# Expert rows added into residual rows in DRAM at every step, instead of gathered per token at the end

### Which function is being tuned?

```python
def layer_forward(x, c, ...):
    ...
    x = x + g_a * (mix @ w_out)
    h2 = modulate(rms_norm(x, norm2_g), sh_m, sc_m)
    x = x + g_m * hmoe(h2, w_rg, b_rg, w_re, b_re, w_eg, w_eu, w_ed)
    ...
def hmoe(h, ...):
    ...
    for e in range(N_EXPERTS):
        a = jax.nn.silu(h @ w_eg[e]) * (h @ w_eu[e])
        out = out + gates[..., e:e + 1].astype(h.dtype) * (a @ w_ed[e])
    return out
...
y_prompt = rms_norm(xp, final_norm_g)
y_sample = rms_norm(xs, final_norm_g)
```

### Which lines change?

The residual rows of the 1024 prompt tokens are stored in a DRAM tensor during the out projection, and its rows for the 32 sample tokens and 64 spare rows are set to zero. At every step two indexed transfers with addition, one for each block of 64 rows, add `y_rows` to the rows of their tokens; each waits until the one before has landed, since both blocks can hold the same token. Slots that hold no token, and blocks that no step owns, go to the spare rows. `h2` rows move up by one, with a row of zeros in front. The tail reads one row per token with plain transfers from SyncE, and the sums in the tail, on TensorE and VectorE, are gone but for the sample tile. The gathers of a step, the weight loads and the matmuls of the steps are as before.

```diff
             for p, i in enumerate(OUT_ORDER):
...
                 sp.dma_start(x_again[0:rows(i), p % 2, :], x_dram(i)).then_inc(s_x[p % 2], 16)
+                if p >= 2:
+                    store_x1(p - 2)
+            store_x1(TILES - 2)
...
             load_down(0, 1, NE - 1, {})
             load_down(0, 0, 0, {})
+            store_x1(TILES - 1)
             sp.wait_ge(s_routed, EXPERTS_KNOWN)
...
+            sp.wait_ge(s_down, STEPS)
+            sp.wait_ge(s_y_added, 32 * STEPS)
+            for i in TAIL_ORDER:
+                sp.dma_start(y_a[0:rows(i), i, :], y_dram[i * P:i * P + rows(i), :]).then_inc(s_yp[i], 16)
...
             pool.wait_ge(s_h2d[1], 16 * 4)
+            pool.wait_ge(s_zero_rows, 16 * (2 + BLK // NS))
+            pool.wait_ge(s_y_init, 16 * NT)
...
                 if j >= GATHERED_BEFORE:
-                    stored = j - GATHERED_BEFORE
-                    pool.wait_ge(s_y_rows, stored + 1)
-                    pool.dma_start(y_of_slot[stored * P:(stored + 1) * P, :], y_rows[:, stored % 2, :]).then_inc(s_ys[stored % 2], 16)
-            pool.wait_ge(s_ys[0], 16 * (STEPS // 2))
-            pool.wait_ge(s_ys[1], 16 * (STEPS // 2))
-            pool.wait_ge(s_routed, SLOTS_KNOWN)
-            for i in TAIL_ORDER:
-                r = rows(i)
-                for n, y in enumerate((y_a, y_b)):
-                    at_pair = slot_i[0:r, n * TILES + i:n * TILES + i + 1]
-                    pool.indirect_dma_start(y[0:r, i, :], None, y_of_slot, bass.IndirectOffsetOnAxis(at_pair, axis=0)).then_inc(s_yp[i], 16)
+                    done = j - GATHERED_BEFORE
+                    pool.wait_ge(s_y_rows, done + 1)
+                    if done == 0:
+                        pool.wait_ge(s_routed, ROWS_KNOWN)
+                    for half in range(2):
+                        if done + half >= 1:
+                            pool.wait_ge(s_y_added, 16 * (2 * done + half))
+                        to_rows = bass.IndirectOffsetOnAxis(to_row_i[:, half, done:done + 1], axis=0)
+                        pool.indirect_dma_start(y_dram, to_rows, y_rows[BLK * half:BLK * (half + 1), done % 2, :], None,
+                                                compute_op=ALU.add).then_inc(s_y_added, 16)
...
             def keep_y(j):
...
                 if j >= 2:
-                    dve.wait_ge(s_ys[u], 16 * (j // 2))
+                    dve.wait_ge(s_y_added, 32 * (j - 1))
```

More of the change, by code:

```diff
@@ L46 @@
 FAR = 2 * BLOCKS
-SLOTS = BLOCKS * BLK
 EPS = 1e-6
@@ L78, in constants @@
     block_shift = -BLK * np.array([1 + j // 2 if j % 2 == 0 and half == 1 else STREAM + 1 for half in range(2) for j in range(STEPS)])
+    block_own = BLK * np.array([0 if j % 2 == 0 else STREAM * (1 + half) + j // 2 for half in range(2) for j in range(STEPS)])
     parts = {
@@ L93, in constants @@
         "block_shift": np.broadcast_to(block_shift[None, :], (P, BLOCKS)),
+        "block_own": np.broadcast_to(block_own[None, :], (P, BLOCKS)),
         "block_cols": np.pad(np.stack([block_cap, block_shift], axis=1), ((0, P - BLOCKS), (0, 0))),
-        "token_no": (P * np.arange(TILES)[None, :] + s) * (P * np.arange(TILES)[None, :] + s < TOK),
+        "token_no": (P * np.arange(TILES)[None, :] + s + 1) * (P * np.arange(TILES)[None, :] + s < TOK),
+        "spare_row": TOK + 1 + s % BLK,
         "place_no": np.broadcast_to(np.arange(BLK)[None, :], (P, BLK)),
@@ L157, in hybrid_decoder_step @@
     m_dram = nc.dram_tensor("adaln_rows", (1 + NSEQ, 6 * D), F32, kind="Internal").ap()
-    h2_dram = nc.dram_tensor("h2_rows", (TOK, D), F32, kind="Internal").ap()
-    y_of_slot = nc.dram_tensor("y_of_slot", (SLOTS, D), F32, kind="Internal").ap()
+    h2_dram = nc.dram_tensor("h2_rows", (1 + TOK, D), F32, kind="Internal").ap()
+    y_dram = nc.dram_tensor("y_rows_of_tokens", (TOK + BLK, D), F32, kind="Internal").ap()
     with ExitStack() as ctx:
@@ L383, in hybrid_decoder_step @@
         ones16 = at16(R0 + 1536, P)
-        row_of_slot = at(R0 + 1618, 2 * TILES)
         pair_low_i = at(R0 + 2086, 2 * TILES).bitcast(I32)
@@ L388, in hybrid_decoder_step @@
         ended = at(R0 + 2070, NE)
+        ids_f = at(R0 + 2110, 2, STEPS)
+        spare_f = at(R0 + 2158, 2, STEPS)
+        is_own = at(R0 + 936, 2, STEPS, r=BLK)
         expert_f = at(R0 + 2240, 2, STEPS)
@@ L392, in hybrid_decoder_step @@
         assert X_SLOT + 2 * D <= G
-        slot_i = sb("slot_i", [P, 2 * TILES], I32)
+        to_row_i = sb("to_row_i", [BLK, 2, STEPS], I32)
         expert_i = sb("expert_i", [1, 2, STEPS], I32)
@@ L504, in hybrid_decoder_step @@
         s_routed = sem("s_routed")
-        PICKED, GROUPS_CENTRED, EXPERTS_ENDED, TOKENS_MARKED, EXPERTS_KNOWN, WEIGHTS_MARKED, SLOTS_KNOWN = 1, 2, 3, 4, 5, 6, 7
+        PICKED, GROUPS_CENTRED, EXPERTS_ENDED, TOKENS_MARKED, EXPERTS_KNOWN, WEIGHTS_MARKED, ROWS_KNOWN = 1, 2, 3, 4, 5, 6, 7
         s_ranks = sem("s_ranks")
@@ L521, in hybrid_decoder_step @@
         s_y_rstd = sem("s_y_rstd")
-        s_ys = sems("s_y_stored", 2)
+        s_y_init = sem("s_y_rows_initialised")
+        s_zero_rows = sem("s_zero_rows_stored")
+        s_y_added = sem("s_y_added_to_rows")
         s_far = sems("s_far_pages", RING)
@@ L528, in hybrid_decoder_step @@
         s_yp = sems("s_y_of_tile", TILES)
[L529 to L532, removed]
+        TAIL_ORDER = (0, NT, *range(1, NT))
         s_yout = sem("s_y_out")
@@ L686, in _, with store_x1 @@
             sp.dma_start(b_route[:, N_GROUPS:20], a["b_route_expert"].to_broadcast([P, NE])).then_inc(s_w_route_loaded, 16)
+            def store_x1(p):
+                i = OUT_ORDER[p]
+                sp.wait_ge(s_x1, 2 * (p + 1))
+                if i < NT:
+                    sp.dma_start(y_dram[i * P:(i + 1) * P, :], x1[:, i, :]).then_inc(s_y_init, 16)
             for p, i in enumerate(OUT_ORDER):
@@ L864, in _ @@
             pool.tensor_copy(token16, K("token_no")).then_inc(s_pool_steps, 1)
+            zeros = x_slot[0:NS, 0, :]
+            own.wait(own.did(pool.memset(zeros, 0.0)))
+            pool.dma_start(h2_dram[0:1, :], zeros[0:1, :]).then_inc(s_zero_rows, 16)
+            for n in range(1 + BLK // NS):
+                pool.dma_start(y_dram[SEQ + n * NS:SEQ + (n + 1) * NS, :], zeros).then_inc(s_zero_rows, 16)
             for p, i in enumerate(OUT_ORDER):
                 pool.wait_ge(s_h2, 2 * (p + 1))
-                pool.dma_start(h2_dram[i * P:i * P + rows(i), :], h2[0:rows(i), p % 2, :]).then_inc(s_h2d[p % 2], 16)
+                pool.dma_start(h2_dram[1 + i * P:1 + i * P + rows(i), :], h2[0:rows(i), p % 2, :]).then_inc(s_h2d[p % 2], 16)
             pool.wait_ge(s_logits, TILES)
@@ L886, in _ @@
                 if j >= GATHERED_BEFORE:
-                    stored = j - GATHERED_BEFORE
-                    pool.wait_ge(s_y_rows, stored + 1)
-                    pool.dma_start(y_of_slot[stored * P:(stored + 1) * P, :], y_rows[:, stored % 2, :]).then_inc(s_ys[stored % 2], 16)
-            pool.wait_ge(s_ys[0], 16 * (STEPS // 2))
-            pool.wait_ge(s_ys[1], 16 * (STEPS // 2))
-            pool.wait_ge(s_routed, SLOTS_KNOWN)
-            for i in TAIL_ORDER:
-                r = rows(i)
-                for n, y in enumerate((y_a, y_b)):
-                    at_pair = slot_i[0:r, n * TILES + i:n * TILES + i + 1]
-                    pool.indirect_dma_start(y[0:r, i, :], None, y_of_slot, bass.IndirectOffsetOnAxis(at_pair, axis=0)).then_inc(s_yp[i], 16)
+                    done = j - GATHERED_BEFORE
[8 more added lines that the diff above has]
+                                                compute_op=ALU.add).then_inc(s_y_added, 16)
+            pool.wait_ge(s_y_added, 32 * STEPS)
             pool.wait_ge(s_out_a, 16 * 6)
@@ L1477, in _, with of_slots @@
             half_rows = lambda half: slice(BLK * half, BLK * (half + 1))
-            def of_slots(to, low, table, tiles):
+            def of_slots(to, low, table, tiles, halves_to=((0, 0), (1, 1))):
                 pairs_of = [(n * TILES + i, rows(i)) for n in range(2) for i in tiles]
-                for half in range(2):
+                for half, at_rows in halves_to:
                     for m, r in pairs_of:
-                        mm = pe.matmul(psum[half_rows(half), to[0], to[1]:to[1] + STEPS], low[0:r, m, :], table[0:r, m, half * STEPS:(half + 1) * STEPS],
+                        mm = pe.matmul(psum[half_rows(at_rows), to[0], to[1]:to[1] + STEPS], low[0:r, m, :], table[0:r, m, half * STEPS:(half + 1) * STEPS],
                                        start=(m == pairs_of[0][0]), stop=(m == pairs_of[-1][0]))
@@ L1489, in _ @@
             of_slots((2, 0), slot_low, slot_token, range(TILES)).then_inc(s_ids_turned, 1)
+            of_slots((4, 0), slot_low, slot_token, range(TILES), ((1, 0),)).then_inc(s_ids_turned, 1)
             def turn_x(j):
@@ L1549, in _ @@
                 if j == 1:
-                    pe.wait_ge(s_ids_known, 2)
+                    pe.wait_ge(s_ids_known, 3)
                 turn_hid(j)
```

(38 more changed lines are left out.)

### What does the profiler show before the change?

One profiled execution on the slowest core, in us unless ns is written; L12 is line 12 of the kernel. 1 busy time (PEld: TensorE's weight loads), 2 busy tenths in 40 slices (PEclk: granted clock), 3 DMA queues, 4 the chain that ended last, 5 costly groups with the idle time before them and its releaser, 6 DMA issues. The chain is left out here.

```text
span 1131.5 us, 15113 instructions
## 1 busy us (share of the span) xinstructions
PE 1054.8 (93%) x4912; PEld 484.1 (43%) x4912; DVE 609.3 (54%) x1344; ACT 420.8 (37%) x956; POOL 122.7 (11%) x196
## 2 busy tenths in 40 slices
PE   5899989999999998979999999988999999999945
PEld 2564433344455445644444444444333333333312
DVE  2500799999899999767675343344132232232246
ACT  5421853540595623666776222121111111111113
POOL 0302000000000031330000000011011111111042
PEclk9999999999999997799999999989899999999988
DMA  9703516620500040653000121147579496478248
GB/s 340 245 9 96 224 45 257 223 78 0 112 1 1 1 129 26 186 163 79 1 1 24 50 78 52 68 188 309 216 270 396 176 410 232 176 275 317 88 169 328
DMA packets 72565, 170.83 MB, mean 151 GB/s; under 512 B 26567, under 2 KB 43063, under 8 KB 62121
## 3 DMA queue, kind: packets, MB, share of 16 engines
q1 hardware_dynamic: 57996, 122.79, 30.7%
q0 software_dynamic: 14496, 47.12, 11.5%
HBM read 237.20 MB, written 23.91 MB: 231 GB/s over the span
## 5 line engine op out<-in xcount | busy, mean ns | idle before, releaser
L1509 PE MATMUL psum<-mem 128*64 128x512 f32 x768 | 172.1, 601 | 3.7 <-DMA mem<-in_w_exp_up 2.6
L1009 PE MATMUL psum<-mem 128*128 128x512 f32 (+1 forms) x384 | 147.8, 541 | 1.4 <-DVE mem L2074 0.8
L1029 PE MATMUL psum<-mem 128*128 128x512 f32 x320 | 140.7, 595 | 0.0
L1398 PE MATMUL psum<-mem 128*128 128x512 f32 x256 | 113.1, 595 | 0.7 <-issue 0.7
L1009 PEld LDWEIGHTS psum<-mem 128*128 128x128 f32 x384 | 71.7, 190 | 68.9 <-issue 58.8
L1509 PEld LDWEIGHTS psum<-mem 128*64 128x64 f32 x768 | 53.8, 138 | 103.9 <-issue 100.0
L1029 PEld LDWEIGHTS psum<-mem 128*128 128x128 f32 x320 | 59.9, 190 | 77.6 <-issue 76.3
L1533 PE MATMUL psum<-mem 128*64 128x512 f32 x384 | 87.6, 598 | 2.4 <-DVE mem L2607 2.4
L2615 DVE TENSOR_TENSOR mem<-psum,mem 128x256 f32<-128x256 f32 x24 | 10.2, 424 | 143.2 <-ACT mem L2014 143.2
L2170 DVE TENSOR_SCALAR_CACHE_REDUCE marks<-mem,top_try_low 128x384 uint16<-128x384 uint16 (+2 forms) x96 | 84.5, 942 | 0.6
L2605 DVE SCALAR_TENSOR_TENSOR mem<-psum,mem 128x1024 f32<-128x1024 f32 x24 | 30.8, 1284 | 90.8 <-PE psum L1533 90.8
(11 more groups left out here) (409 smaller groups left out, 1395.3 us busy)
## 6 DMA issues: line engine op xcount, KB each, us to landing
mem<-in_w_exp_gate SPq DMA_DIRECT2D x48, 1024.0 KB
mem<-in_w_exp_up SPq DMA_DIRECT2D x48, 1024.0 KB
mem<-in_w_exp_down SPq DMA_DIRECT2D x48, 1024.0 KB
mem<-in_w_ada SPq DMA_DIRECT2D x24, 1024.0 KB, 15.0
y_of_slot<-mem POOLq DMA_DIRECT2D x24, 512.0 KB, 4.1
mem<-in_x_prompt SPq DMA_DIRECT2D x16, 512.0 KB, 4.6
mem<-in_w_in SPq DMA_DIRECT2D x3, 2048.0 KB, 7.6
h_rows<-mem POOLq DMA_DIRECT2D x8, 512.0 KB, 2.9
```

What stands on the lines that cost most here:

```text
L1009: mm = pe.matmul(bank[0:rows(i), 0:width], h_t[:, k, cols(i)], w[:, k, 0:width], start=(k == 0), stop=(k == KT - 1))
L1029: mm = pe.matmul(bank[:, 0:n_t], w[:, k, c0:c0 + P], h_t[:, k, t0:t0 + n_t], start=(k == 0), stop=(k == KT - 1))
L1398: mm = pe.matmul(psum[0:r, 2 * (p % 2) + c, :], mix_t[:, k, cols(i)], w_out[:, k, c * 512:(c + 1) * 512], start=(k == 0), stop=(k == KT - 1))
L1509: mm = pe.matmul(psum[half_rows(half), 2 + u, :].rearrange("p (n f) -> p n f", n=2), x_slot_t[:, u, k, half_rows(half)], gate_up_w[2 * u + ...
```

### What were the times without the change?

| | |
|---|---|
| time, median of 3 runs | 1132.53 us (1132.12 to 1135.09) |
| span of the profiled execution | 1131.5 us |
| TensorE (PE) busy | 1054.8 us, 93% |
| VectorE (DVE) busy | 609.3 us, 54% |
| ScalarE (ACT) busy | 420.8 us, 37% |
| GpSimd (POOL) busy | 122.7 us, 11% |
| first gather of expert rows issued | 773.27 us |
| last expert rows' store issued | 1084.57 us |

### Faster or slower?

New time over old: 1.0244, so slower.

The changed kernel takes 1160.01 us (median of 4 runs, 1158.28 to 1161.23) against 1132.32 us before (4 runs): a ratio of 1.0244, 95% interval 1.0227 to 1.0261. It is slower by 27.7 us. The profiled execution spans 1157.9 us, 26.4 us more than before.

What follows compares the result with a forecast made beforehand. TensorE's 12.12 us period was taken to bound the expert steps, GpSimd's serial indexed reads the tail. From 1131.5, less 11.5 for the earlier end, plus 2 at the front, came 1122 us, range 1112 to 1146.

Steps and rivals of the forecast that it cites:

- What bounds the kernel before: Expert steps: TensorE's repeated period of 12.12 us; after the last expert rows: GpSimd's 18 serial indexed reads, about 1.3 us apart.
- The tail: Behind the last pair, at about 1095: nine plain loads, last square about 1112, scale and store, end at 1120.
- The price of an addition: Behind the last rows: no row prices an addition; put at 4.5 us unhindered, so the pair ends at about 1095.
- What the forecast took as likeliest: Whole kernel: the end comes 11.5 us earlier, the front costs 2 us, 1122 us in all; faster given 0.68.
- the other side: Expert steps: loaded additions take 7.5 us, pairs 15; some 20 steps each lose 2.9 us, about 1180; slower given 0.26.
- The front: Before the expert steps: the first gather waits for the last residual tile's store behind 6 MB of weights; 2 us added.

### Why was the prediction wrong?

The main cause of the 27.7 us is the serial chain of 48 indexed additions. Each waits for the landing of the one before, 6.70 us on average, so a step's pair takes 13.39 us where TensorE needs 12.12 us for a step. The row buffers fill (VectorE waits 145 us for them), GpSimd issues each gather only behind the second addition of a pair, and TensorE, waiting 16.5 us for gathered rows, takes the chain's pace. Until all rows are in DRAM 47.1 us are lost; the shorter tail gives back 22.1 us. With any one part of the chain's length taken away the loss is gone: 1129.0 us when the two halves add into separate tensors and so need not wait for each other (the second half's rows left out of the sums), 1126.8 us with no weight loads from the third step on (so with the wrong experts' weights), 1121.4 us when the transfers overwrite instead of adding (so a row keeps only what was written last), against 1160.0 us for the changed kernel and 1131.1 us for the kernel before.

- **What bounds the kernel before** was read rightly: TensorE's 12.12 us for a step, and in the tail indexed reads issued one after another.
- **The tail** was read rightly: 25 us were forecast behind the last landed addition (from 1095 to 1120), and 24.8 were measured. ScalarE and VectorE set its pace at about 1.4 us for each tile.
- **The price of an addition** is the step that failed. The forecast put "an unhindered addition at 4.5" us, and undisturbed they landed after 4.5 and followed each other at about 5 us. But its sum used this price only for the last pair behind the steps, where nothing else moves, and put the additions inside the 24 steps at nothing. From the first addition to the last landing that made 10.4 us more than the 272.55 us until the last store before; 47.1 were measured, so 36.7 us are missing from the sum, about the whole miss. In a stretch with the transfer engines 95% busy, additions were 9.2 to 10.4 us apart. The gathers of the kernel before had shown how a transfer is stretched there: 4.3 us at best and 7.5 at the median.
- **What the forecast took as likeliest**, that a pair fits into a step, left a margin of only 2 us (10 against 12.12). The way in which the time was said to end on the other side, 7.5 us for each addition, a pair of 15, full row buffers and about 1180 us, is the chain that was measured, at 6.7, 13.4 and 1160; that its pace reaches TensorE mostly through late gathers was not foreseen. It was given 0.26 for slower, and the range ended at 1146; the weight loads, known from the profile before, should have made it the likeliest case.
- **The front**: 2 us were forecast for the first gather's wait for the last residual tile's store, which stands behind the weights. The first rows came 1.4 us later, but that this is near the forecast is in part luck. The first gather waits 1.66 us after its indices are copied, before 0.28; yet it is issued earlier, at 772.36 instead of 773.27, as the last store of `h2` rows came 2.8 us earlier in this profile. The 1.4 us arise behind it: the weights of the second step let TensorE start at 795.75 instead of 795.36, and these matmuls took 9.86 us instead of 9.04, as the granted clock lay at its lower level (0.50, 1.2 GHz) for some 5 us instead of 4, after TensorE had idled for 2.9 us (before 2.6). From the last store of `h2` rows to the first expert rows' transfer it is 61.3 us against 57.1; single profiles do not settle what of that is the wait's.
- **What the sum would have been with a pair that fits** is nearest to the run without weight loads: 1126.8 us, where 1122 was forecast. Overwriting came to 1121.4 us, but there each transfer is cheaper too. So the tail and the front were off by a few us at most, and the missing term is the chain in the steps.

The wait itself could not be dropped alone, since a token may have rows in both halves. The Trainium skill, "DMA: Bandwidth & Descriptors", section "Rules for kernel authors", states that an accumulating transfer reads its destination and writes it later, and that another write landing in between is lost. No run here shows this, as none let two additions meet in one tensor.

### What carries over to other kernels?

Work moved from a tail into a loop is free only if its chain fits into the loop's period under the loop's own transfers: price a serial chain with the loaded landing times, count all its links, and compare it with the period before the tail is looked at. Look also at what the waiting engine issues next: here a gather stood in line behind the wait. When the margin is small, a transfer's order, its kind and its neighbours each decide; giving each half a destination of its own, or a write instead of an addition, brought the chain back below the period here, though neither run computes the layer, and what adding up two destinations in the tail would cost was not measured. A shorter tail shows up in full only when what feeds it is not later.

### What did the runs show of the hardware?

An indexed addition of 64 rows of 4 KB into DRAM costs more than writing the same rows: landed after 4.5 us undisturbed against 3.2, with 1.42 us of GpSimd's issue against 0.90. It also takes more of the transfer engines. The software queue between 810 and 1125 us (packets, MB, share of 16 engines), in the run with two tensors and in the run that overwrites:

```profile
q0 software_dynamic: 6720, 23.07, 35.2%
```

```profile
q0 software_dynamic: 6720, 23.07, 24.7%
```

The same packets and bytes take 10.5% of 315 us more, 33 us, or 0.7 us of all engines for each of the 48 additions. Where four transfers ran by themselves at the end of the steps, it is the same: in the run without weight loads four additions kept the engines busy for 38.4% of 20 us, 1.9 us each, and in the run that overwrites four writes for 33.3% of 14.4 us, 1.2 us each.

Additions one after another leave the engines idle for most of their time, even with nothing beside them: in the changed kernel's last eight they are busy 1.9 us of 5.1 each. The Trainium skill, "DMA: Bandwidth & Descriptors", section "Anatomy of one DMA — SWDGE (gpsimd) path", puts most of a transfer's fixed cost into the confirmation from the memory written. No run here shows where the idle time goes; that two additions in flight together landed after 5.4 us each at the median, while a pair one after another took about 10 us, shows that much of it can be overlapped.
